# One VectorE instruction for the low parts of two weight stages, in the feed-forward stages of a two-block transformer kernel

**Trace summary.** How to read it: one execution, slowest core, us unless ns; L and a number is a source line. 1 busy time by engine, 2 the same in 40 slices (tenths; PEclk the granted TensorE clock), 3 DMA queues, 4 the chain that set the end, 5 groups by cost and what they waited for, 6 DMA issues and landing times.

```text
span 2551.8 us, 35509 instructions
## 1 busy us (share of the span) xinstructions
PE 2541.6 (100%) x11930; PEld 2135.2 (84%) x11930; DVE 1769.9 (69%) x2642; ACT 1211.5 (47%) x1502; POOL 73.0 (3%) x123
## 2 busy tenths in 40 slices
PE   9999999999999999999999999999999999999998
PEld 7889998888888888888887778888888888888887
DVE  6666668788787875556978866666757676765444
ACT  5545545555555544445544444444544444444443
POOL 2000000000000000001011100000000000000000
PEclk9999999999999999999999999999999999999999
DMA  7666656766666665666666556665666666666664
GB/s 218 192 179 169 163 179 189 204 189 189 192 193 189 190 198 186 199 194 195 198 177 180 169 188 192 195 192 184 197 193 190 196 189 197 189 195 205 199 193 156
DMA packets 359369, 483.79 MB, mean 190 GB/s; under 512 B 22984, under 2 KB 170640, under 8 KB 359024
## 3 DMA queue, kind: packets, MB, share of 16 engines
q1 hardware_dynamic: 352768, 476.13, 62.4%
q0 software_dynamic: 2112, 5.31, 0.9%
q10 hardware_dynamic: 4400, 1.19, 0.2%
HBM read 480.41 MB, written 2.14 MB: 189 GB/s over the span
## 4 chain that ended last, share of the span: by engine, by line
PE 96%; DVE 2%; issue 0%; ACT 0%; POOLq 0%; POOL 0%; DVEq 0%; ACTq 0%
PE acc L1600 27%; PE acc L1602 27%; PE acc L1601 27%; PE acc L1828 3%; PE X L1828 3%; PE X L1835 2%; PE acc L1835 2%; PE acc L1884 1%; PE acc L1883 1%; PE acc L1882 1%; DVE wlo L903 1%; PE X L1971 0%; PE X L1709 0%; PE T L1722 0%; DVE qkt_s L928 0%
## 5 line engine op out<-in xcount | busy, mean ns | idle before, releaser
L903 DVE TENSOR_TENSOR wlo<-raw,whi 128x1024 fp32r<-128x1024 f32 (+1 forms) x916 | 1099.6, 1205 | 675.6 <-ACT whi L512 671.8
L512 ACT ACTIVATE whi<-raw 128x1024 fp32r<-128x1024 f32 (+1 forms) x916 | 947.5, 1043 | 1037.4 <-PE acc L1602 867.4
L1600 PE MATMUL acc<-whi,xt 128*128 128x512 f32 (+1 forms) x1824 | 701.4, 385 | 1.1 <-DVE wlo L903 0.8
L1602 PE MATMUL acc<-whi,xt 128*128 128x512 f32 (+1 forms) x1824 | 696.0, 382 | 0.0
L1601 PE MATMUL acc<-wlo,xt 128*128 128x512 f32 (+1 forms) x1824 | 695.8, 381 | 0.0
L1600 PEld LDWEIGHTS acc<-whi,xt 128*128 128x128 f32 x1824 | 342.5, 188 | 63.7 <-DVE wlo L903 1.7
L1602 PEld LDWEIGHTS acc<-whi,xt 128*128 128x128 f32 x1824 | 342.3, 188 | 61.5
L1601 PEld LDWEIGHTS acc<-wlo,xt 128*128 128x128 f32 x1824 | 342.5, 188 | 60.6
L1600 PE MATMUL acc<-whi,ht_hi 128*128 128x512 f32 x616 | 239.7, 389 | 0.0
L1602 PE MATMUL acc<-whi,ht_lo 128*128 128x512 f32 x616 | 239.7, 389 | 0.0
L1601 PE MATMUL acc<-wlo,ht_hi 128*128 128x512 f32 x616 | 239.6, 389 | 0.0
(11 more groups left out here) (323 smaller groups left out, 2288.1 us busy)
## 6 DMA issues: line engine op xcount, KB each, us to landing
raw<-in_w_up_dram SPq DMA_DIRECT2D x176, 512.0 KB, 3.8
raw<-in_w_down_dram SPq DMA_DIRECT2D x176, 512.0 KB, 4.3
raw<-in_w_gate_up_dram SPq DMA_DIRECT2D x176, 512.0 KB, 4.3
raw<-in_w_in_dram SPq DMA_DIRECT2D x256, 256.0 KB, 3.3
raw<-in_w_out_dram SPq DMA_DIRECT2D x64, 512.0 KB, 3.8
raw<-in_w_in_dram SPq DMA_DIRECT2D x64, 512.0 KB, 3.7
raw<-in_w_in_dram SPq DMA_DIRECT2D x128, 192.0 KB, 3.0
raw<-in_w_ple_gate_dram SPq DMA_DIRECT2D x32, 512.0 KB, 4.8
```

Source lines behind the costliest of these rows:

```text
L512: act.activation(whi[:, s, :, 0:w.width], raw[:, s, :, 0:w.width], ACT.Copy).then_inc(hi_made, 1)
L903: dve.tensor_tensor(wlo[:, s, :, 0:w.width], raw[:, s, :, 0:w.width], whi[:, s, :, 0:w.width].bitcast(F32), ALU.subtract).then_inc(lo_made, 1)
L1600: pe.matmul(out_, h_, wh_, start=(j == 0 and kk == 0), stop=False)
L1602: done = pe.matmul(out_, l_, wh_, start=False, stop=(j == w.n - 1 and kk == KS - 1))
```

**Timings so far.**

- median of 3 runs: 2553.18 us
- span of the profiled execution: 2551.8 us
- TensorE busy: 2541.6 us, 11930 matmuls
- VectorE busy: 1769.9 us, 2642 instructions
- ScalarE busy: 1211.5 us, 1502 instructions
- low parts of weights (L903): 916 instructions, 1099.6 us
- high parts of weights (L512): 916 instructions, 947.5 us
- chain of waits that ended last: TensorE 96%, VectorE 2%
- mean DMA rate: 190 GB/s
- 2536 to 2538 us: VectorE 0.00, ScalarE 0.00 us busy, DMA share 0.00

**Reference program.**

```python
# first block
h = rms_norm(x, ffn_norm_g)
a, g = jnp.split(h @ w_up, 2, axis=-1)                  # (256, 2048) @ (2048, 11264)
a = causal_dwconv(a, conv_w, conv_b)                    # three taps over the tokens
x = x + (jax.nn.gelu(a, approximate=False) * g) @ w_down  # (256, 5632) @ (5632, 2048)
# second block
gate, up = halves of rms_norm_2(x, norm_ffn) @ w_gate_up  # (256, 2048) @ (2048, 11264)
x = x + (jax.nn.silu(gate) * up) @ w_down
```

**Change tried.**

`lo` gets an argument `at_once`. With 2, one VectorE instruction makes the low parts of stages j and j+1 (2048 columns, two neighbouring slots), after a wait for the high part of stage j+1, and adds 2 to `lo_made`. The pieces that followed stage j and stage j+1 follow the instruction, in that order. All windows of `up`, `down`, `up2` and `down2` use it (528 stages, 264 instructions); the other phases keep one stage at a time. The queues of SyncE, ScalarE and TensorE are as before.

```diff
-            def lo(w, after={}):
-                for j in range(w.n):
+            def lo(w, after={}, at_once=1):
+                for j in range(0, w.n, at_once):
                     s = w.slot(j)
-                    dve.wait_ge(hi_made, w.stages_to(j))
-                    dve.tensor_tensor(wlo[:, s, :, 0:w.width], raw[:, s, :, 0:w.width],
-                                      whi[:, s, :, 0:w.width].bitcast(F32), ALU.subtract).then_inc(lo_made, 1)
-                    for piece in after.get(j, []):
-                        piece()
+                    slots = slice(s, s + at_once)
+                    dve.wait_ge(hi_made, w.stages_to(j + at_once - 1))
+                    dve.tensor_tensor(wlo[:, slots, :, 0:w.width].rearrange("p s k c -> p (s k) c"),
+                                      raw[:, slots, :, 0:w.width].rearrange("p s k c -> p (s k) c"),
+                                      whi[:, slots, :, 0:w.width].rearrange("p s k c -> p (s k) c").bitcast(F32),
+                                      ALU.subtract).then_inc(lo_made, at_once)
+                    for jj in range(j, j + at_once):
+                        for piece in after.get(jj, []):
+                            piece()
...
-                lo(a, pieces)
+                lo(a, pieces, 2)
...
-                   if phase == "up" else {} if first else {2: [lambda: glu_split(i - 1)]})
+                   if phase == "up" else {} if first else {2: [lambda: glu_split(i - 1)]}, 2)
...
-            lo(ws[0], {**ffn_tail("up", FF // W - 1), 9: [lambda: ffn_split(FF // W - 1)]})
+            lo(ws[0], {**ffn_tail("up", FF // W - 1), 9: [lambda: ffn_split(FF // W - 1)]}, 2)
...
-                lo(ws[n], pieces)
+                lo(ws[n], pieces, 2)
...
-            lo(ws[0], ffn_tail("up2", FF // W - 1, True))
+            lo(ws[0], ffn_tail("up2", FF // W - 1, True), 2)
...
-                lo(ws[n], {3: [lambda: add(n - 1, ws[n - 1])], 8: [lambda: squared_times_gain(n - 1)]})
+                lo(ws[n], {3: [lambda: add(n - 1, ws[n - 1])], 8: [lambda: squared_times_gain(n - 1)]}, 2)
```

**Outcome.** The edit cost 0.88% of the run time.

| | median of 5 runs | lowest to highest |
|---|---|---|
| before | 2553.44 us | 2553.04 to 2554.80 |
| after | 2576.09 us | 2574.67 to 2577.33 |

The changed kernel is slower by 22.65 us, a ratio of 1.0088 with the interval [1.0076, 1.0100]. The profiled execution of the changed kernel is the slowest of its five, 2577.33 us; its span is 2575.7 us, 23.9 longer than the span before.

A forecast was written before the change was run, and what follows sets the result against it. TensorE was taken as the bound (busy 1413.00 of 1413.00 us in the feed-forward stages), so VectorE's saving was worth nothing. Six stall terms sum to 17.5 us, giving a median of 2570.7 us, chance 0.64, range 2560 to 2583.

The forecast's parts named there:

- Item 2: First up pair, window a: pair (4,5) done too late for stage 4; loss 0.7 us.
- Item 3: First up pair, window g: mean and rstd write 2.93 us later, delaying weight loads and pair (2,3); loss 3.6 us.
- Item 1: Down windows 1 to 3: pair (8,9) late behind transposes and ScalarE's block split; 3.3 us per window, 10.0 us total.
- Item 4: First up2 pair, window a: pair (4,5) done too late for stage 4; loss 0.9 us.
- 5. down2, window 0: Pair (8,9) late for stage 8 behind transpose groups and ScalarE's split; loss 1.2 us.
- 6. last four stages: One half of the rows runs first, so stage 20 is needed before pair (20,21) is done; loss 1.1 us.
- loops: The two loops, 20 steady iterations: pairs done 0.9 us ahead of need at the tightest place; loss nothing.
- rival C: Much slower, chance 0.14: first half, clock falls in stalls, 14 us, 2585; second half, a loop overruns, 20 more, 2591.
- Rival A: Less or nothing: slack holds, 2553 us, chance 0.10; half way, load trouble missing and down losing less, 2562, chance 0.09.
- Rival B: Faster: fewer VectorE instructions shrink TensorE's matmul spacing; 1.5% would give 2549 us; chance 0.03.
- What to look for: 264 low parts of 2.30 us; six kinds of TensorE wait, none in loops; ScalarE's wait 1.5 us longer; spacing unchanged.
- the ring: Four slots feeding TensorE; slack of a low part before its need predicted to fall from 5.6 to 1.6 us.

The follow-up runs named there:

- the whole change, with the down stall filled: Ten unused 128-column matmuls put before stage 8 in down windows 1 to 3, on the changed kernel: 2573.36 us.
- Down alone: Pairs only in the four windows of `down`, one low part at a time everywhere else, as in the kernel before: 2568.34 us.
- the last two kernels: Changed kernel with singles only where a wait was: 2553.49 us; with transposes spread out and singles in first `up`/`up2` pair and last four stages: 2553.55 us.
- the kernel with two instructions: Changed kernel's wait and order of pieces, but two instructions of 1024 columns, each with its own signal, in place of one of 2048: 2565.01 us.

**Why the prediction was right, and 5 us short.**

**The sum, term by term.** The two profiled executions run the same 11930 matmuls in the same order, so the delay of each can be read by subtracting its start before from its start after. The first matmul of stage 8 in down window 1, for example, moves from 1011.86 to 1019.74, by 7.9 us. The delay grows only in the places below; they stand in the order of the execution, with the delay of TensorE behind each. A visible wait costs some 0.3 us more than its idle time: idle time counts from the recorded end of the last matmul, 0.16 us after the next would have started (0.39 against a spacing of 0.23), and the second matmul follows the first 0.33 us later and not 0.23.

| | predicted | measured | delay behind it |
|---|---|---|---|
| 2. first up pair, window a | 0.7 | 0.8 | 0.8 |
| 3. first up pair, window g | 3.6 | 4.1 less 1.7 of the clock: 2.4 | 4.9 |
| 1. down windows 1 to 3 | 10.0 | 15.2 less 3x1.7 of the clock: 10.1 | 20.1 |
| 4. first up2 pair | 0.9 | 1.1 | 21.2 |
| 5. down2, window 0 | 1.2 | 1.4 | 22.6 |
| 6. last four stages | 1.1 | 1.2 | 23.8 |
| loops | 0 | 0 | |
| clock after long stalls | not in the sum | 4x1.7=6.8 | |
| sum | 17.5 | 23.8 | |

This is the profiled execution, the slowest of five; between the medians it is 22.65 us.

**The failed step** is that a stall was priced at its own length. "The granted clock falls in a stall" is rival C's first half, and it came true, beside the forecast and not in place of it. The clock is a term of 6.8 us that the sum put at nothing. It was held unlikely because the rows at the end of the kernel show a clock near full over 4 us without a matmul. Those rows were misread as a bound. They are one execution: there the clock fell 4.5 us after the last matmul, but 2.0 us after it in the kernel *the whole change, with the down stall filled* (last matmul done at 2564.2, fall at 2566.2). And a tail in which no work resumes says nothing of a stall amid work: in the trace of before TensorE never stood longer than 0.64 us between two matmuls. In the changed kernel the clock fell after all four stalls of 2.19 to 2.97 us, and each time just after work had resumed. Rival C's price, up to 3.5 us a fall, was too high for these four, at 1.7 each; the longer fall shown above cost about 2.9. The Trainium skill, "TensorE: Matmul & The Clock Gate", section "HAM oscillation", says that bursts with long gaps between them start cold. The four falls agree with it in direction, with 1.7 us lost after each.

**Item 1** was right in each step. Predicted for window 1: stage 8's pair from 1012.23 on a clock by which stage 0 starts at 989.60. Measured: 1017.39, 5.2 later, of which 4.9 are there at the window's adds already (998.10 against 993.16), all of them from items 2 and 3 with their clock fall. The pairs (4,5) and (6,7) and both runs of transposes come in the predicted order and lengths. That the total came out to 0.1 us is in part luck. TensorE has four small matmuls ahead of stage 6 in window 1, which the prediction left out (this line is from before),

```profile
1005.93 0.60 PE L1913 MATMUL X<-ident,p_s 128*128 128x128 f32 x4
```

so that stage 8 is needed there at 1011.86 and not at 1011.36. Nothing is lost at stage 6, and 3.1 us at stage 8; windows 2 and 3 lose 0.35 at stage 6 and 3.2 at stage 8, 3.5 each. The forecast had 3.3 in each. Down alone, where nothing shifts it, has a wait of 2.82 in window 1. The split moved by one stage confirms the path, and spreading the pieces removes it.

**Item 2** was right, and lacked a part that changes nothing in the end. Stage 4 was to start at 457.28 instead of 456.60, and it did, in before and after:

```profile
456.60 0.61 PE L1828 MATMUL acc<-xt,whi 128*128 128x512 f32 x2
```
```profile
457.28 0.70 PE L1832 MATMUL acc<-xt,whi 128*128 128x512 f32 x2
```

Of this delay 0.5 us had arisen at stage 0 already, where the prediction had none: the pair (0,1) follows the residual's transposes. Item 4 is alike, with 0.6 us at stage 0 and 0.5 at stage 4.

**Item 3** had the right mechanism, 1.2 us too large. The mean moved by 457.06-454.10=2.96, as predicted (2.93), but rstd's read was issued at 468.25, only 2.12 later than 466.13: GpSimd's first operation after the mean took 0.19 us where it had taken 1.08 before. (There it ended at 455.43, and a low part on VectorE at 455.39; whether the one held up the other was not tried.) The loads came 471.46-468.25=3.2 after the write's end where 3.5 had been carried over from the earlier trace rows. In the profiles of the other kernels that use pairs in this window TensorE's wait was 2.52 to 2.65 us.

**The instruction** was sized by extension of a line through two rows to 2.30 and measured 2.291, and its saving was worth nothing, as said. The Trainium skill, "VectorE: DVE Perf Modes", section on the TRN2 errata, has a formula by which an estimate of 2.29 us comes out; the trace agrees, at 2.291.

**Rival A** (half way, 2562) is excluded by 14 us. **Rival B** is excluded by the last two kernels at 1.0002 and 1.0001. **Rival C**'s second half, a loop that overruns, did not occur: no wait in either loop.

**What to look for** was met in the low parts' number and time, the six kinds of place, the three longest waits and the loops. Two points were not. ScalarE's wait for the transposes grew from 3.47 to 4.22, by 0.75 and not 1.5, because high part 8 itself came later, at 1009.35, after 2.68 us of waiting for its load. And a differing matmul spacing was named as a sign of being wrong: after the four stalls it was 0.43 us and not 0.23 until the clock was back, which is the missing term. Such waits for late loads in `down` cost nothing, as they hid in the slack:

```profile
ACT whi L512 <- DMA raw<-in_w_down_dram: 37.0, 18, 3.9
```

**What to carry to other kernels.**

Making hand-offs coarser to save fixed cost on an engine off the path spends the slack of the ring: here 5.6 us of it became 1.6, and places where other work was queued between two stages turned into stalls. Find these places first (whatever stands between two instructions in the queue, on both producing engines); done only elsewhere, or with the work spread out to one piece between two merged instructions, the same merge is free. Off the path it was worth nothing; what it gives on an engine that is the bound was not tried. A stall of TensorE of some 2 us or more should be priced with the clock that may fall after it: mostly 1.7 us more here, once 2.9, on a wait of 3.

**What was not expected of the hardware.**

- The granted clock dropped to 0.50 for 3.4 us after TensorE stood idle for 2.19, 2.83, 2.97 and 2.95 us amid full work. In the kernel with two instructions it did after waits of 1.78, 2.17 and one of 2.28 us, and not after the other of 2.28. In down alone it did not after 2.01 us near the kernel's start (TensorE idle until 10.02). Waits of 1.14 us or less never brought it down. So the length of the wait alone does not decide; what does is open. That a fall comes or not, and lasts 3.4 or 6.8 us, could explain why these kernels scatter by 2 to 4 us between runs and the two last ones mostly don't, but that was not tried.
- 2.4 us of unused matmuls within the stall kept the clock at 1.00; 0.9 us of them, leaving 1.93 to 2.08 us idle, did not.
- A second VectorE instruction starts 0.09 us before the first one's recorded end, so merging two saves 0.07 us of the engine's time for 0.16 us of "busy".
- While a write of 256 values went to HBM (about 9 us), the loads of weights slowed to a crawl, before and after alike: 20 to 53 GB/s from 463 to 469 us in after, against some 400 from 471 on. With the hand-off by pairs that became visible. That the write is the cause is inferred from the order of events; no run leaves it out.
